# Weights of a 32-expert layer: larger up-projection pieces, and three edits around the stream of weights

### Which function is being tuned?

```python
def hybrid_layer(h, ...):                      # 256 tokens, width 1024, float32
    xn = rms_norm(h, ln1_w)
    proj = xn @ w_in                           # attention, GLA and merge-gate columns
    o_a, o_b = dilated_mixer(a_qkv), gla_mixer(gq, gk, gv, gog, glr, ...)
    mixed = gate_a * (o_a @ w_proj_a) + gate_b * (o_b @ w_proj_b)
    h = h + mixed @ w_out
    return h + moe_ffn(rms_norm(h, ln2_w), ...)   # then a final rms_norm

# moe_ffn: top 4 of 32 experts per token, for each expert e on its rows xb:
    hu = xb @ w_up[e] + b_up[e]                # w_up[e]: 1024 x 2048, 8 MB
    x_glu = jnp.minimum(hu[:, :D_FF], SWIGLU_LIMIT)
    x_lin = jnp.clip(hu[:, D_FF:], -SWIGLU_LIMIT, SWIGLU_LIMIT)
    act = x_glu * jax.nn.sigmoid(SWIGLU_ALPHA * x_glu) * (x_lin + 1.0)
    return act @ w_down[e] + b_down[e]         # w_down[e]: 1024 x 1024, 4 MB
```

### Which lines change?

Up projection: from the fourth expert on, two neighbouring chunks are one load of 4 MB with 32 KB of consecutive memory per partition, into two neighbouring places; the rows of an expert are dealt to partitions in fours instead of twos (ln2 weights, gather and first gather follow). Start: the first norm's weight is broadcast to 128 partitions by a DMA instead of by two matmuls from one row; the fill matmuls are counted anew, and the first weight split is cut in two. First experts: places are signalled as used in halves, the first half chunk of expert 0's down weights goes to the space of another tile once the router's logits are done, expert 0 uses PSUM banks of its own and a gather moves into its up projection. End: the last expert's transposes go between the two down chunks of the expert before, and the shares of that expert are added after the last down projection.

```diff
-        ln1_r = arena[0:1, V0:V0 + D]
-        one_r = arena[0:1, V0 + D:V0 + D + P]
+        ln1_b = at(V0, D)
...
-        chunk_at = [at(T0, CHUNK), at(G0, CHUNK), ring[:, 2, :], ring[:, 0, :], ring[:, 1, :], ring[:, 3, :],
-                    ring[:, 4, :], ring[:, 5, :]]
-
+        chunk_at = [at(G0, CHUNK), at(G0 + CHUNK, CHUNK)] + [ring[:, n, :] for n in range(6)]
+        pair_at = [at(G0, 2 * CHUNK)] + [ring[:, 2 * n:2 * n + 2, :].rearrange("p a n -> p (a n)") for n in range(3)]
+        ODD_LANDED = {1: 2, 3: 3, 5: 3, 7: 2}
+
+
+        def load_up_pair(sp, e, c, n):
+
+            rows = w_up[0, bass.ds(e, 1), c * 512:c * 512 + 512, :]
+            sp.dma_start(pair_at[n % PLACES // 2], rows.rearrange("e (p s) n -> p (e s n)", s=4))\
+              .then_inc(chunk_in[n % PLACES], 16)
 
         def load_up(sp, e, c, n):
 
-            rows = w_up[0, bass.ds(e, 1), c * 256:c * 256 + 256, :]
-            sp.dma_start(chunk_at[n % PLACES], rows.rearrange("e (p s) n -> p (e s n)", s=2))\
-              .then_inc(chunk_in[n % PLACES], 16)
+            rows = w_up[0, e, c // 2 * 512:c // 2 * 512 + 512, :].rearrange("(p s) n -> p s n", s=4)
+            sp.dma_start(chunk_at[n].rearrange("p (s n) -> p s n", s=2), rows[:, 2 * (c % 2):2 * (c % 2) + 2, :])\
+              .then_inc(chunk_in[n], 16)
...
+        half_place = xnT[:, :, :].rearrange("p k t -> p (k t)")
+
+
+        def place_half(n, half):
+            return chunk_at[n][:, half * HALF:half * HALF + HALF]
+
+
+        first_down_at = ((half_place, place_half(0, 0)), (place_half(0, 1), place_half(1, 0)))
+
+
+        def load_down_half(sp, e, d, half, dst, landed):
+            rows = w_down[0, e, d * 512:d * 512 + 512, :].rearrange("(p s) n -> p s n", s=4)
+            sp.dma_start(dst.rearrange("p (s n) -> p s n", s=2), rows[:, 2 * half:2 * half + 2, :]).then_inc(landed, 16)
+
+        def load_up_half(sp, e, c, half, dst, landed):
+            rows = w_up[0, e, c // 2 * 512:c // 2 * 512 + 512, :].rearrange("(p s) n -> p s n", s=4)
+            sp.dma_start(dst, rows[:, 2 * (c % 2) + half, :]).then_inc(landed, 16)
...
+            sp.dma_start(ln1_b, ln1_w.broadcast_to([P, D])).then_inc(ln1_in, 16)
...
                 if c == C_WO:
                     sp.wait_ge(proj_done, PROJ_UNITS)
-                    load_up(sp, 0, 2, 2)
+                    load_up(sp, 1, 0, 4)
 
             sp.wait_ge(w_low_ok, 2 * (DENSE - DENSE_RING + 1))
+            load_up(sp, 0, 2, 2)
+            sp.wait_ge(w_low_ok, 2 * (DENSE - DENSE_RING + 2))
             load_up(sp, 0, 3, 3)
-            sp.wait_ge(w_low_ok, 2 * (DENSE - DENSE_RING + 2))
-            load_up(sp, 1, 0, UP_CHUNKS)
             for n in range(SPLITS):
                 sp.wait_ge(proj_done, UNITS - SPLITS + n + 1)
-                load_up(sp, 1, 1 + n, UP_CHUNKS + 1 + n)
+                load_up(sp, 1, 1 + n, 5 + n)
 
 
             def up_chunks(e, base, n):
 
-                for c in range(UP_CHUNKS):
-                    sp.wait_ge(chunk_used, base + (n + c - PLACES + 1))
-                    load_up(sp, e, c, n + c)
+                for c in range(UP_CHUNKS // 2):
+                    sp.wait_ge(chunk_used, base + (n + 2 * c + 1 - PLACES + 1))
+                    load_up_pair(sp, e, c, n + 2 * c)
 
             def down_chunks(e, base, n):
 
@@ -406,8 +434,23 @@
                     down_chunks(e + u, base, UP_CHUNKS + PER_EXPERT * u + UP_CHUNKS)
 
             LAST = TURNS - 1
-            down_chunks(0, 0, 2 * UP_CHUNKS)
-            one_turn(0, 0, UNROLL, 1)
+            sp.wait_ge(lg_ps, 2)
+            load_down_half(sp, 0, 0, 0, first_down_at[0][0], early_in[0])
+            sp.wait_ge(half_used, 1)
+            load_down_half(sp, 0, 0, 1, first_down_at[0][1], chunk_in[0])
+            sp.wait_ge(chunk_used, 1)
+            load_down_half(sp, 0, 1, 0, first_down_at[1][0], early_in[1])
+            sp.wait_ge(half_used, 2)
+            load_down_half(sp, 0, 1, 1, first_down_at[1][1], chunk_in[1])
+            for c in range(UP_CHUNKS):
+                sp.wait_ge(half_used, 3 + c)
+                load_up_half(sp, 2, c, 0, place_half(2 + c, 0), early_in[2 + c])
+                sp.wait_ge(chunk_used, 3 + c)
+                load_up_half(sp, 2, c, 1, place_half(2 + c, 1), chunk_in[2 + c])
+            down_chunks(1, 0, 3 * UP_CHUNKS + DOWN_CHUNKS)
+
+            sp.wait_ge(chunk_used, 2 * UP_CHUNKS + DOWN_CHUNKS)
+            one_turn(0, 0, UNROLL, 2)
             with sp.Fori(1, LAST) as i:
                 one_turn(i * UNROLL, i * TURN_CHUNKS, UNROLL)
             one_turn(LAST * UNROLL, LAST * TURN_CHUNKS, UNROLL - 1)
...
-            w_high(0)
             for n in range(4):
                 t, j = n // 2, n % 2
+                if n == 2:
+                    act.wait_ge(first_half_in, 16)
+                    act.activation(split_w(0, 0)[:, :, 0:P], half_chunk(0)[:, :, 0:P], ACT.Copy).then_inc(w_part_ok, 1)
                 act.wait_ge(xT_ps, n + 1)
                 part = (slice(4 * j, 4 * j + 4), slice(t * P, t * P + P))
                 act.activation(x_split[:, 0, part[0], part[1]], ps[2 + n][:, :].rearrange("p (k t) -> p k t", k=4),
                                ACT.Copy).then_inc(x_high_ok, 1)
+            act.activation(split_w(0, 0)[:, :, P:2 * P], half_chunk(0)[:, :, P:2 * P], ACT.Copy).then_inc(w_high_ok, 1)
...
-            fill(16)
-            pe.wait_ge(one_ok, 1)
-            pe.wait_ge(ln1_in, 16)
-            mm(ps[6][:, :], one_r, ln1_r[:, 0:512], True, True)
-            mm(ps[7][:, :], one_r, ln1_r[:, 512:D], True, True).then_inc(ln1_ps, 1)
-            fill(8)
+            fill(50)
...
-                fill(5)
-            fill(8)
+                fill(2)
+            fill(5)
...
+            def odd_landed(i, n, last):
+                pe.wait_ge(chunk_in[n % PLACES], i * 16 + 16 * (ODD_LANDED[n % PLACES] + int(last)))
+
+            def up_part(i, m, n, c, s, banks, last_of_all):
+                w = chunk_at[n % PLACES]
+                for side in range(2):
+                    for half in range(2):
+                        col = (2 * s + side) * D + half * 512
+                        ins = mm(half_bank(banks[side], half), xin[:, m % 2, 2 * c + s, :], w[:, col:col + 512],
+                                 False, last_of_all)
+                return ins
+
+            def first_up():
+
                 for c in range(UP_CHUNKS):
-                    chunk_landed(i, first + c)
-                    if first_of_all and c == 1:
+                    chunk_landed(0, c)
+                    if c == 1:
                         for t in range(TT):
                             ins = mm(ps[3][:, 2 * E:3 * E], ones[:, :], taken_b[:, t, :], t == 0, t == 1)
                         ins.then_inc(count_ps, 1)
                         pe.wait_ge(xin_ok, 1)
-                    w = chunk_at[(first + c) % PLACES]
-                    for s in range(2):
-                        for side in range(2):
-                            for half in range(2):
-                                col = (2 * s + side) * D + half * 512
-                                ins = mm(half_bank(side, half), xin[:, m % 2, 2 * c + s, :], w[:, col:col + 512],
-                                         False, c == UP_CHUNKS - 1 and s == 1)
-                    ins.then_inc(chunk_used, 1)
+                    up_part(0, 0, c, c, 0, FIRST_BANK, False).then_inc(half_used, 1)
+                    if c == 0:
+                        first_gather(1, range(6, KT)).then_inc(xin_ps, 1)
+                    up_part(0, 0, c, c, 1, FIRST_BANK, c == UP_CHUNKS - 1).then_inc(chunk_used, 1)
+                    if c == UP_CHUNKS - 2:
+                        pe.wait_ge(sel_ok, TT)
+                        for t in range(TT):
+                            pe.wait_ge(low_ok[t], 1)
+                        gather()
...
+            def up(i, m, first, half_signals=0, halves_landed=False, between=None, by_chunk=False):
+
+
+                up_bias(m)
+                for c in range(UP_CHUNKS):
+                    if by_chunk or c % 2 == 0:
+                        chunk_landed(i, first + c)
+                    if halves_landed:
+                        pe.wait_ge(early_in[2 + c], 16)
+                    ins = up_part(i, m, first + c, c, 0, (0, 1), False)
+                    if c < half_signals:
+                        ins.then_inc(half_used, 1)
+                    up_part(i, m, first + c, c, 1, (0, 1), c == UP_CHUNKS - 1).then_inc(chunk_used, 1)
                     if between is not None:
                         between(c)
...
+            def expert_pe(i, u, first=False, halves_landed=False):
+
+                def at_n(k):
+                    return i * UNROLL + (u + k)
+
+                def first_between(c):
+                    if c == 0:
+                        act_transposed(at_n(1))
+
+                if not first:
+                    act_transposed(at_n(1))
+                pe.wait_ge(xin_ok, at_n(2))
```

(227 more changed lines are left out.)

133 lines of the change are left out of this document (42 added, 91 removed).

### What did one profiled run look like?

How to read it: one execution, slowest core, us unless ns; L and a number is a source line. 1 busy time by engine, 2 the same in 40 slices (tenths; PEclk the granted TensorE clock), 3 DMA queues, 4 the chain that set the end, 5 groups by cost and what they waited for, 6 DMA issues and landing times.

```text
span 1262.9 us, 17164 instructions
## 1 busy us (share of the span) xinstructions
PE 1157.4 (92%) x7200; PEld 595.4 (47%) x7201; DVE 447.0 (35%) x767; ACT 247.8 (20%) x353; POOL 11.9 (1%) x31
## 2 busy tenths in 40 slices
PE   8999999999999999888888888888888888888887
PEld 7998987888633343333333333333333333333332
DVE  5663547666532233222222222233222222222233
ACT  5444545554301010010000000010001000000012
POOL 2000000000000000000000000000000000000000
PEclk9999999999999999999999999999999999999999
DMA  9455333467799999999999999999999999999995
GB/s 297 165 197 192 126 134 140 143 265 280 314 428 427 427 429 428 429 428 429 428 429 427 429 430 427 430 427 430 428 429 429 427 430 428 429 429 427 428 427 231
DMA packets 57373, 456.91 MB, mean 362 GB/s; under 512 B 6429, under 2 KB 8617, under 8 KB 32730
## 3 DMA queue, kind: packets, MB, share of 16 engines
q1 hardware_dynamic: 56472, 454.30, 87.0%
q10 hardware_dynamic: 866, 2.10, 0.4%
HBM read 455.34 MB, written 1.05 MB: 361 GB/s over the span
## 4 chain that ended last, share of the span: by engine, by line
PE 49%; DMA 48%; DVE 2%; ACT 1%; issue 1%; SPq 0%; DVEq 0%; ACTq 0%
PE ps L1287 47%; DMA ring<-in_w_up_dram 36%; DMA arena<-in_w_up_dram 11%; DMA arena<-in_ln_w_dram 0%; PE ps L1431 0%; PE ps L1718 0%; PE ps L1633 0%; ACT w_split L513 0%; PE ps L1306 0%; DVE w_split L796 0%; DVE arena L955 0%; PE ps L1537 0%; PE ps L1528 0%; PE ps L1397 0%; DVE h_sb L1254 0%
## 5 line engine op out<-in xcount | busy, mean ns | idle before, releaser
L1287 PE MATMUL ps<-ring,arena 128*64 128x512 f32 x2304 | 515.3, 595 | 65.5 <-DMA ring<-in_w_up_dram 65.5
L1287 PEld LDWEIGHTS ps<-ring,arena 128*64 128x64 f32 x2304 | 158.0, 137 | 392.1 <-issue 264.9
L1287 PE MATMUL ps<-arena 128*64 128x512 f32 (+3 forms) x932 | 203.8, 551 | 23.4 <-DMA arena<-in_w_up_dram 21.0
L1189 DVE TENSOR_SCALAR arena<-ps 128x512 f32<-128x512 f32 x32 | 22.1, 691 | 498.3 <-PE ps L1287 498.3
L796 DVE TENSOR_TENSOR w_split<-ring,w_split 128x2048 fp32r<-128x2048 f32 x48 | 109.8, 2291 | 110.2 <-ACT w_split L513 110.1
L1287 PEld LDWEIGHTS ps<-arena 128*64 128x64 f32 (+2 forms) x932 | 77.6, 146 | 135.7 <-issue 90.1
L705 ACT ACTIVATE arena<-arena 128x512 f32<-128x512 f32 x32 | 20.2, 631 | 561.6 <-DVE arena L1189 561.6
L1287 PE MATMUL ps<-w_split,x_split 128*128 128x512 f32 x528 | 123.3, 392 | 0.5 <-ACT arena L545 0.5
L1287 PEld LDWEIGHTS ps<-w_split,x_split 128*128 128x128 f32 x528 | 98.4, 188 | 21.3 <-issue 1.2
L513 ACT ACTIVATE w_split<-ring 128x2048 fp32r<-128x2048 f32 x48 | 91.7, 1910 | 64.6 <-PE ps L1287 58.4
L1287 PE MATMUL ps<-x_split,w_split 128*128 128x256 f32 x768 | 94.2, 284 | 0.0
(11 more groups left out here) (237 smaller groups left out, 612.3 us busy)
## 6 DMA issues: line engine op xcount, KB each, us to landing
ring<-in_w_up_dram SPq DMA_DIRECT2D x96, 2048.0 KB, 34.8
ring<-in_w_down_dram SPq DMA_DIRECT2D x47, 2048.0 KB, 35.3
arena<-in_w_up_dram SPq DMA_DIRECT2D x32, 2048.0 KB, 34.8
ring<-in_w_in_dram SPq DMA_DIRECT2D x18, 2048.0 KB, 7.8
arena<-in_w_down_dram SPq DMA_DIRECT2D x16, 2048.0 KB, 35.3
ring<-in_w_proj_b_dram SPq DMA_DIRECT2D x2, 2048.0 KB, 7.6
ring<-in_w_out_dram SPq DMA_DIRECT2D x2, 2048.0 KB, 12.7
ring<-in_w_in_dram SPq DMA_DIRECT2D x2, 1024.0 KB, 8.9
```

The source lines that it names most:

```text
L1189: dve.tensor_scalar(glu_c, ps[0][:, :], LIMIT, None, ALU.min).then_inc(glu_ok, 1)
L1287: return pe.matmul(dst, lhsT, rhs, start=start, stop=stop, skip_group_check=True)
```

### How fast was the old version?

| what | before |
|---|---|
| median of 3 runs, us | 1264.33 |
| the profiled execution, us | 1264.69 |
| its span in the profile, us | 1262.9 |
| PE (TensorE) busy | 1157.4 us, 92% |
| VectorE busy | 447.0 us, 35% |
| ScalarE busy | 247.8 us, 20% |
| read from HBM | 455.34 MB |
| PE waiting for w_up chunks to land | 65.5 + 21.0 us |

### What did the forecast say?

The prediction took the expert part to be bound by the stream of weights, with DMA busy all the time at 429 GB/s. Gains of 2 + 3.5 + 3 + 1 = 9.5 us gave 1255 us, 80% range 1247 to 1261.5 us.

### Did it help?

The kernel needs nearly the same time, 0.16% less.

The changed kernel takes 1262.51 us (median; 1260.5 to 1266.7) against 1264.43 us (1263.67 to 1265.35) before: ratio 0.9984, 95% interval 0.9977 to 0.9991. It is faster by 1.9 us, where 9.5 us were forecast, and its executions lie further apart. The profiled one is among its faster ones.

The account below looks back on a forecast made before the run.

Parts of the forecast that it names:

- Start: Opening up to the dense part: broadcasting the norm weight by DMA instead of two one-row matmuls saves about 2 us.
- First experts: Weight stream at 335 to 345 us: half a chunk loaded ahead and places freed in halves save about 3.5 us.
- Long runs: Up weights of 29 experts: 464 fewer runs per engine, some 0.02 us each, at most 9 us; 3 us taken.
- End: Last two experts: the reorder removes PE's 2.5 us stop, but PE waits for a whole 4 MB piece; 1 us gained.
- The strongest way to a slower kernel that was named: Expert stream: longer PE stops lower the clock and PE falls behind, about 1272 us; slower was given 0.07.

### Why was the prediction wrong?

The forecast was 1255 us, a sum of four terms (start 2, first experts 3.5, long runs 3, end 1 us); measured were 1262.51 us, a gain of 1.9 us. The direction was right and the size was not: of the 5.5 us of the first two terms 0.6 us were left at 400 us, and the last term changed its sign.

The main cause: the long runs deal an expert's rows to the partitions in fours, so the first gather reads every fourth float of the residual as weights, and not every second. With that one step put back, the changed kernel took 1257.2 us, 5.3 us less, out of the 7.6 us that were missing; with it put into the kernel before, that took 1270.63 us, 6.1 us more. (Both are kernels for measuring: expert 0's columns don't match the order of its weights in them.) Both ways round it is the largest single effect found.

- **Start, forecast 2 us from the norm's weight broadcast by DMA: the size is right up to the router.** The dense part reaches it 2.2 us earlier; how much of that is the broadcast, and how much the recounted fill and the first weight split in two halves, was not taken apart. In the changed kernel that lead is gone again when the first place comes free.
- **First experts, forecast 3.5 us, the step that failed.** The forecast counted places freed in halves and half a chunk loaded ahead, and took the path from the router to expert 0's first up matmul as unchanged, though the first gather on it follows the new order of the rows. On that path 12 weight loads of 128 x 128 took 2.88 us instead of 1.49, and those after them likewise; the clock went from 2.4 to 1.2 GHz (0.50 granted from 335 to 340 us) behind the first of them; and the first half chunk took 3.28 us instead of 1.94. The first place came free at 341.08 us; it had been 341.12 before, and with the step put back it is 336.65 us. Of the 4.4 us between the changed kernel and that one, some 3.1 are the loads (the first up matmul starts at 337.75 and not at 334.67 us) and 1.3 the clock (3.28 against 1.94 us). All three kernels traced that read every fourth column there lose the clock between 330 and 345 us, and none of the four that read every second does. With the long runs undone alone, so that the step is gone and the halves stay, the stream is 5.1 us ahead at 400 us; the start's 2.2 us taken off, 2.9 us are left of the forecast 3.5. So the term itself was about right, and what it left out was wrong.
- **Long runs, 32 KB a partition instead of 16, forecast 3 us of at most 9; 3.7 us came in the stream, 1.9 us in the time.** The forecast had some 0.02 us saved per run; a run of 32 KB takes an engine 1.218 us in the packet records, two of 16 KB 2 x 0.615 us, which is 0.012 us or 1% less. From 400 to 1200 us 344.22 MB are moved instead of 342.63, which is 3.7 us. But with the gather at every second column both times, the kernel with long runs took 1257.2 us and the one with them undone 1259.08 us; of the rest, 2.2 us go at the end, as the next point shows. The Trainium skill (DMA: Bandwidth & Descriptors, Where 436 GB/s comes from) puts the ceiling of SBUF's ports at 435 GB/s; the 430 GB/s measured here lie just below it. The same section of the Trainium skill has the HBM side bind loads into SBUF at some 358 GB/s; the measured rate is above that, and the measurement decides.
- **End, forecast a gain of 1 us, a loss of 0.7 us instead.** The forecast read 2.5 us between the last expert but one and the last transposes as TensorE standing idle; it stood for 1.4 us of them. The new order of the last two experts removes this stop, but the end is 34.4 us behind the last up landing instead of 33.7. With the long runs undone alone it is 32.2 us: the order gains 1.5 us, and the long runs with their 4 MB pieces cost 2.2. The first suspect, 16 matmuls behind one landing in place of 8, was tested by splitting the last expert's pieces alone, in the kernel with the gather's step put back: 1256.81 against 1257.2 us, no gain to speak of. By then TensorE was behind already. In the execution profiled there, 1.7 us of that is a fall of the clock behind a wait of 2.63 us for a 4 MB piece (32 instructions in 8.78 instead of 7.09 us); how much is the falls and how much the waits in general stays open.
- **The strongest way to a slower kernel that was named** (waits for 4 MB pieces gather TensorE's idle time into longer stops, the clock falls in them, TensorE no longer keeps up) came about in its first two steps. The waits for up pieces became fewer and longer (at most 2.8 us, 1.7 before), and the granted clock from 400 to 1200 us was 0.97. Each of the 14 falls of the clock in that stretch starts in a wait of 2.2 to 2.8 us for such a piece, or at most 1.3 us behind it. With the long runs undone alone, in 2 MB pieces, no wait for an up piece is longer than 1.4 us, and the clock stayed at 1.00. The last step did not come: TensorE (PE) was busy for 731.95 of 800 us and kept up with the stream, whose rate didn't fall.

The Trainium skill (SBUF — State Buffer, Specifications (TRN2)) gives SBUF lines of 16 bytes, of which an access pattern must hit each at least twice for full bandwidth. The trace agrees: a step of 8 bytes (every second float) hits a line twice, and 12 loads take 1.49 us; a step of 16 bytes (every fourth) hits it once, and they take 2.88 us.

### What carries over to other kernels?

When a DMA layout is changed for longer runs, look up who reads the data in the matching order: every engine whose step in SBUF grows is part of the change. Here both readers of the residual slowed down, TensorE's weight loads (2.88 instead of 1.49 us for twelve) and ScalarE's copies (2.13 instead of 1.21 us), and putting the first back alone gave the 5.3 us. In front of a stream that is the bottleneck, a few microseconds between the last early load and the first freed place are paid in full (a load that went 4.4 us earlier was worth 5.3 us here), and a slow stretch there can take TensorE's clock with it. Test a bundle by taking out one part: here one part, as it was put in, ate 3.4 of the 5.4 us that the three others had earned.

### What did the runs show of the hardware?

- A TensorE weight load of 128 x 128 float32 took 0.12 us with a step of 8 bytes and 0.24 us with 16, and the matmuls that the 16-byte loads feed took about as long at 2.4 GHz as at 1.2 GHz (2.80 and 2.86 us for twelve). ScalarE shows the same step: its copy of 128 x 1024 floats from the residual took 1.22 us at 8 bytes and 2.13 us at 16.
- From 345 to 400 us, where the changed kernel loads half chunks, an 8 KB run took an engine 0.325 us in the mean and 0.309 in the median, a 16 KB run 0.623 and 0.613 us: 4% more per byte by the mean, 1% by the median.
- With 4 MB pieces the clock fell 14 times between 400 and 1200 us, though PE was busy for 731.95 of 800 us, each time in or shortly behind a wait of 2.2 to 2.8 us; with 2 MB pieces, waits of at most 1.4 us and 716.18 us busy it didn't fall once.
